# The first tile's routing in four parts of two heads each, with an opening in another order

### Which function is being tuned?

```python
def peer(h, w_q, sub_keys, expert_u, expert_v):
    q = (t @ w_q).reshape(T, PEER_HEADS, 2, PEER_DHALF)          # 8 heads
    s = jnp.einsum('thpd,hpnd->thpn', q, sub_keys)               # 128 keys per half
    ts, ti = lax.top_k(s, PEER_TOPK)                             # 16 of each half
    cand_s = (ts[:, :, 0, :, None] + ts[:, :, 1, None, :]).reshape(T, PEER_HEADS, PEER_TOPK * PEER_TOPK)
    cand_i = (ti[:, :, 0, :, None] * PEER_NKEYS + ti[:, :, 1, None, :]).reshape(T, PEER_HEADS, PEER_TOPK * PEER_TOPK)
    best_s, best_j = lax.top_k(cand_s, PEER_TOPK)                # 16 of the 256 pairs
    ids = jnp.take_along_axis(cand_i, best_j, axis=-1)
    gates = jax.nn.softmax(best_s.astype(jnp.float32), axis=-1).astype(h.dtype)
    ...
        act = jax.nn.gelu(jnp.einsum('td,thkd->thk', xb, expert_u[idb]), approximate=False)
        return jnp.einsum('thk,thkd->td', gtb * act, expert_v[idb])
```

### What does the change do?

The first tile's expert numbers, softmax, gelu, coefficients and v rows are handled in four quarters (two heads, 32 picks each). A v transfer of the first tile now brings 32 picks of each of four tokens, so that a quarter's v rows need that quarter alone. VectorE takes u rows of one quarter while it routes the next pair, and the routing of pairs 1 to 3 lies in the first ticks of item 0, beside the mixer of item 1. Of the first tile's 128 v transfers 120 are now issued in the ticks of item 0 (96 before). Four things change ahead of the routing: the x load is issued first, on ScalarE's queue, and `w_out`, `w_q` and the keys wait for the last part of `w_in`; a square root on an unused tile is run by ScalarE at the start and after the silu; the 31 products of one channel chunk are summed by GpSimd in a tree of five adds instead of 31 TensorE products with the identity (62 instructions); three of the output projection's eight chunks are moved ahead of the matmul for the mean. The core of the diff:

```diff
-EARLY = {ROUTE + 5: (0, 12), ROUTE + 8: (12, 24)}
-TAKEN = 24
+QUARTERS = 4
+GELU_AT = (4, 6, 14, 25)
+U_QUARTERS = [8] * 4 + [16] * 2 + [5, 5, 2, 2, 2, 2, 7, 7] + [4] + [3] * 8 + [2, 2]
+V_QUARTERS = [0] * 5 + [32] + [0] + [4, 6, 6, 6, 6, 2, 2] + [0] + [1, 1, 1, 2, 1, 1, 1, 1, 1, 2, 3, 3] + [2] * 4 + [3] * 10 + [0]
+PARKED = 3
...
-V_FIRST = [0] * 8 + [11, 17, 12, 12, 8, 5, 5, 3, 3, 3, 8, 3, 3, 3, 3, 3, 11, 11, 4] + [9] * 12 + [0, 0, 1]
...
-V_OWN = {0: V_FIRST, 1: V_CONV, 3: V_LIGHT, 4: V_ALONE, 5: V_SHORT, 6: V_LIGHT, 7: V_ALONE, 8: V_SHORT}
-
-U_END = [8, 26, 26, 26, 8, 26, 26, 8, 26, 26]
+V_OWN = {0: V_QUARTERS, 1: V_CONV, 3: V_LIGHT, 4: V_ALONE, 5: V_SHORT, 6: V_LIGHT, 7: V_ALONE, 8: V_SHORT}
+
+U_END = [25, 26, 26, 26, 8, 26, 26, 8, 26, 26]
...
-V_PLAN = {0: [(10, 42, 0, 0, 96)], 1: [(0, 25, 0, 96, 128), (29, 42, 1, 0, 56)],
+
+V_PLAN = {0: [(0, 42, 0, 0, sum(V_QUARTERS))], 1: [(0, 25, 0, sum(V_QUARTERS), 128), (29, 42, 1, 0, 56)],
...
+    def opening():
+        first, second = ([key for tick in ticks for key in u_at(0, tick)] for ticks in (range(4), range(4, 6)))
+        some = [key for tick in range(6) for key in v_at(0, tick)]
+        return first[:-PARKED - 1] + merged(first[-PARKED - 1:], some[:PARKED]) + merged(second, some[PARKED:])
+
+    FETCHES = opening() + [key for n in range(ITEMS + 1) for tick in range(0 if n else 6, TICKS)
+                           for key in merged(u_at(n, tick), v_at(n, tick))]
...
-            load_x(0)
             load_params()
-            load_keys()
             load_w_pool(0)
+            sp.wait_ge(s_win[3], 16)
             load_w_out(0)
             load_w_q(0)
+            load_keys()
             for tick in range(TICKS):
...
+            def first_conv():
+
+                pool.wait_ge(s_p2, 1)
+                left = HC + 1
+                while left > 2:
+                    half = (left + 1) // 2
+                    nc.gpsimd.tensor_tensor(prod[:, 0:left - half, :], prod[:, 0:left - half, :],
+                                            prod[:, half:left, :], ALU.add).then_inc(s_p2, 1)
+                    left = half
+                    pool.wait_ge(s_p2, 1 + len([h for h in (16, 8, 4, 2) if h >= left]))
+                nc.gpsimd.tensor_tensor(zc[:, CC - 1, :], prod[:, 0, :], prod[:, 1, :], ALU.add).then_inc(s_c2, 1)
+
             nc.gpsimd.memset(w_pool[:, :, :], 0.0).then_inc(s_wpz, 1)
...
@@ -605,10 +650,11 @@
                         pool.wait_ge(s_ids, routed(m, i // SPICK))
                     table, index = eu, ids[:, i:i + 1]
                 else:
-                    if i == 0:
-                        pool.wait_ge(s_idsT, m + 1)
-                    a, b = place(m, i)
-                    t = per_band(m) * a + b
+                    if m == 0 and i % LS == 0:
+                        pool.wait_ge(s_idsT, upto(0, i // LS))
+                    elif i == 0:
+                        pool.wait_ge(s_idsT, upto(m))
...
+            def exponents(m, part):
+                act.wait_ge(s_e, upto(m, part))
+                logit = best[:, columns(m, part)]
+                nc.scalar.activation(logit, logit, ACT.Exp).then_inc(s_exp, 1)
+
+            def gelu_of(n, part=0):
+                cols = columns(n, part)
+                done(act, ("u", n, cols.stop - 1))
+                nc.scalar.activation(dots[:, cols], dots[:, cols], ACT.Gelu).then_inc(s_gelu, 1)
...
+            def keep_quarter(part):
+                act.wait_ge(s_cturn, upto(0, part))
+                nc.scalar.copy(coefT[:, 0, LS * part:LS * (part + 1)], coef_turned[part]).then_inc(s_cT, 1)
+
+            def keep_scores():
+                act.wait_ge(s_sc2, 1)
+                act.wait_ge(s_k1st, 16)
+                nc.scalar.copy(x_out[:, :], psB[:, :]).then_inc(s_sck, 1)
+
+            def lay_out_quarter(g):
+                part, g4 = divmod(g, LS // GROUP)
+                act.wait_ge(s_cT, upto(0, part))
+                if g >= 2:
+                    done(act, ("v", 0, GROUP * (g - 1) - 1))
+                for q in range(COPIES):
+                    r = slice(q * LS, (q + 1) * LS)
+                    dst = laid_off(q)[r, g % 2 * GROUP:(g % 2 + 1) * GROUP].rearrange("p (b a) -> p b a", a=4)
+                    src = coefT[r, 0, LS * part:LS * (part + 1)].rearrange("p (a b) -> p b a", a=4)
+                    step(nc.scalar.copy(dst, src[:, 2 * g4:2 * g4 + 2, :]))
+                settle()
+                act.sem_inc(s_strip, 1)
...
-                for k in range(HC + 1):
+                step(nc.scalar.activation(prod[:, 0, :], zbuf[:, CC - 1, 0:P], ACT.Identity,
+                                          bias=chan[:, 0, CC - 1, BIAS:BIAS + 1], scale=chan[:, 0, CC - 1, 0:1]))
...
+            def root_table():
+                nc.scalar.activation(junk[:, :], eps[:, :], ACT.Sqrt)
 
...
                         .then_inc(s_qT, 1)
 
+            act.dma_start(xb[:, :], x_source(0)).then_inc(s_x, 16)
             for j in range(4):
                 act.dma_start(w_in[:, 2 * j:2 * j + 2, :],
                               A["w_in"][0, 2 * j * P:(2 * j + 2) * P, :].rearrange("(c p) n -> p c n", p=P))\
                     .then_inc(s_win[j], 16)
             act.wait_ge(s_ones, 1)
+            root_table()
             for tick in range(SCORES):
                 mixer(0, tick)
                 if tick == GATE_SIGMOID:
                     first_products()
+                if tick == SILU:
+                    root_table()
                 if tick == NORM2:
                     keep_keys()
             first_queries()
-            mixer(0, FINISH)
+            keep_scores()
+            exponents(0, 0)
             for n in range(ITEMS + 2):
                 for tick in range(TICKS):
+                    if (n, tick) == (0, 3):
+                        exponents(0, 1)
+                    if (n, tick) == (0, 5):
+                        exponents(0, 2)
...
+            def turn_quarter(out, in_, part):
+                for q in range(COPIES):
+                    last = nc.tensor.matmul(out[q * LS:(q + 1) * LS, :], in_[:, SPICK * part:SPICK * (part + 1)],
+                                            ident[:, :].rearrange("p (j q) -> p q j", q=COPIES)[:, q, :],
+                                            start=True, stop=True)
+                return last
+
+            def turn_quarter_ids(part):
+                pe.wait_ge(s_idf, upto(0, part))
+                turn_quarter(ids_turned[part], idf[0], part).then_inc(s_iT, 1)
+
+            def turn_quarter_coefficients(part):
+                pe.wait_ge(s_coef, upto(0, part))
+                if part == 1:
+                    pe.wait_ge(s_idsT, upto(0, 2))
+                turn_quarter(coef_turned[part], coef, part).then_inc(s_cturn, 1)
 
...
-            def first_conv():
-                pe.wait_ge(s_p2, 1)
-                for k in range(HC + 1):
-                    last = nc.tensor.matmul(p_c2, ident[:, :], prod[:, k, :], start=k == 0, stop=k == HC)
-                last.then_inc(s_c2, 1)
...
             params()
+            taps()
             pe.wait_ge(s_ones, 1)
             for _ in mixer(0, TURN_X):
                 pass
@@ -1085,30 +1202,37 @@
                     pass
             for _ in mixer(0, POOL_MIX):
                 pass
-            first_conv()
             pe.wait_ge(s_yc, 1)
             pe.wait_ge(s_yp, 1)
             project_out(0, 0, True, False)
-            for _ in mixer(0, MEAN):
+            project_out(0, 1, False, False)
+            for _ in mixer(0, OUT_B):
                 pass
-            project_out(0, 1, False, False)
-            for tick in (VAR, OUT_B, OUT_C):
+            pe.wait_ge(s_c2, 1)
+            for tick in (MEAN, VAR, OUT_C):
                 for _ in mixer(0, tick):
                     pass
             turn_keys()
             for _ in mixer(0, TURN_X1):
                 pass
             first_queries()
-            for _ in mixer(0, FINISH):
-                pass
+            turn_quarter_ids(0)
             for n in range(ITEMS + 1):
                 for tick in range(TICKS):
+                    if (n, tick) == (0, 5):
+                        turn_quarter_ids(1)
+                    if (n, tick) == (0, 6):
+                        turn_quarter_ids(2)
+                        turn_quarter_ids(3)
+                    for part in range(QUARTERS):
+                        if (n, tick) == (0, GELU_AT[part] + (part == 0)):
+                            turn_quarter_coefficients(part)
                     for v in ended(n, tick, TURN):
                         turn_coefficients(v)
                     if tick == TURN_H and n + 1 < ITEMS:
                         turn_h(n + 1)
                     tokens = v_at(n, tick)
...
+            def turned_quarter(part):
+                dve.wait_ge(s_iT, upto(0, part))
+                chain(nc.vector.tensor_scalar(idsT[:, 0, LS * part:LS * (part + 1)], ids_turned[part],
```

(127 more changed lines are left out.)

67 lines of the change are left out of this document (35 added, 32 removed).

### What did one profiled run look like?

How to read it: one execution, slowest core, us unless ns; L and a number is a source line. 1 busy time by engine, 2 the same in 40 slices (tenths; PEclk the granted TensorE clock), 3 DMA queues, 4 the chain that set the end, 5 groups by cost and what they waited for, 6 DMA issues and landing times.

```text
span 3111.2 us, 23586 instructions
## 1 busy us (share of the span) xinstructions
PE 2181.8 (70%) x7198; PEld 754.7 (24%) x7198; DVE 2165.7 (70%) x5644; ACT 268.7 (9%) x515; POOL 2048.1 (66%) x2184
## 2 busy tenths in 40 slices
PE   7231797558877975488976376858997638675599
PEld 6211222222222221122322121312332212110122
DVE  4899478996777786727279997883718999646500
ACT  2110110100001000010100100101011010000000
POOL 0357467767677775666767677777676767767675
PEclk9665898779998988799988688969998868887799
DMA  6589899999999999999999999999999999999998
GB/s 246 198 315 409 313 371 409 410 410 409 381 409 410 400 410 411 402 403 388 408 374 391 395 401 408 410 401 410 388 410 363 405 392 409 410 401 410 402 410 343
DMA packets 331690, 1201.35 MB, mean 386 GB/s; under 512 B 40995, under 2 KB 41387, under 8 KB 329515
## 3 DMA queue, kind: packets, MB, share of 16 engines
q0 software_dynamic: 313344, 1140.99, 93.1%
q1 hardware_dynamic: 17130, 49.94, 4.2%
q10 hardware_dynamic: 1088, 8.91, 0.7%
HBM read 1188.82 MB, written 10.87 MB: 386 GB/s over the span
## 4 chain that ended last, share of the span: by engine, by line
PE 29%; DMA 22%; POOL 21%; DVE 19%; issue 8%; ACT 1%; ACTq 0%; DVEq 0%; POOLq 0%
POOL rows L617 21%; PE acc L1013 19%; DMA rows<-in_expert_v,idsT 17%; DVE rows L1461 9%; DMA rows<-in_expert_u,ids 3%; PE psA L828 2%; DVE psB L1189 2%; PE psB L956 2%; PE psA L881 2%; PE psB L864 1%; DMA w_in_sb<-in_w_in 1%; DVE work L1276 1%; DVE work L1269 1%; DVE work L1266 1%; DVE work L1310 1%
## 5 line engine op out<-in xcount | busy, mean ns | idle before, releaser
L1013 PE MATMUL acc<-rows,strip 128*32 128x512 f32 x4352 | 1411.9, 639 | 430.2 <-DMA rows<-in_expert_v,idsT 402.7
L1461 DVE CUSTOM_DVE_ANT_0 rows<-rows,psH 128x1024 f32<-128x1024 f32 x1088 | 1288.2, 1218 | 290.6 <-DMA rows<-in_expert_u,ids 268.6
L617 POOL DMA_INDIRECT rows<-in_expert_u,ids x1088 | 1020.0, 938 | 570.4 <-issue 300.3
L617 POOL DMA_INDIRECT rows<-in_expert_v,idsT x1088 | 1027.0, 944 | 469.7 <-issue 302.6
L1013 PEld LDWEIGHTS acc<-rows,strip 128*32 128x32 f32 x4352 | 337.7, 114 | 1412.4 <-issue 739.7
L1189 DVE SCALAR_TENSOR_TENSOR psB<-zbuf,chan,psB 128x128 f32<-128x128 f32 (+1 forms) x841 | 201.8, 328 | 1.7 <-DVE work L1212 1.2
L828 PE MATMUL psA<-w_out_sb,hT 128*128 128x512 f32 x320 | 164.9, 661 | 53.9 <-ACTq L694 38.5
L1468 DVE TENSOR_TENSOR x_out<-acc,x_out 128x1024 f32<-128x1024 f32 x10 | 12.2, 1222 | 238.7 <-PE acc L1013 238.3
L864 PE MATMUL psB<-w_in_sb,hT 128*128 128x512 f32 x288 | 140.6, 638 | 48.5 <-DVE hT L1170 48.5
L956 PE MATMUL psB<-w_q_sb,hT 128*128 128x512 f32 x288 | 140.5, 637 | 33.0 <-DVE hT L1170 33.0
L881 PE MATMUL psA<-w_in_sb,hT 128*128 128x512 f32 x288 | 131.5, 604 | 0.0
(11 more groups left out here) (185 smaller groups left out, 1334.9 us busy)
## 6 DMA issues: line engine op xcount, KB each, us to landing
rows<-in_expert_u,ids POOLq DMA_INDIRECT x1088, 11.6
rows<-in_expert_v,idsT POOLq DMA_INDIRECT x1088, 10.5
w_in_sb<-in_w_in ACTq DMA_DIRECT2D x4, 2176.0 KB, 18.1
w_in_sb<-in_w_in SPq DMA_DIRECT2D x4, 2176.0 KB, 23.4
w_out_sb<-in_w_out SPq DMA_DIRECT2D x2, 4096.0 KB, 18.5
w_q_sb<-in_w_q SPq DMA_DIRECT2D x2, 4096.0 KB, 24.1
x_out<-x_mid SPq DMA_DIRECT2D x10, 512.0 KB
x_mid<-x_mix SPq DMA_DIRECT2D x8, 512.0 KB, 6.7
```

Source lines behind the costliest of these rows:

```text
L617: nc.gpsimd.indirect_dma_start(out=rows[:, j, :], out_offset=None, in_=table[:, :], in_offset=bass.IndirectOffsetOnAxis(ap=index, axis=0))\
L1013: last = nc.tensor.matmul(acc[LS * a:LS * (a + 1), half:half + 512], strip[:, first:first + LS], rows[:, at % RING, half:half + 512], star ...
L1461: nc.vector.tensor_tensor_reduce(rows[:, j, :], rows[:, j, :], psH[:, :], 1.0, 0.0, ALU.mult, ALU.add, dots[:, r:r + 1]).then_inc(s_free[j ...
```

### How long did it take before?

| what | value |
|---|---|
| time, median of 3 | 3112.04 us |
| the profiled execution: its time / its span | 3113.27 / 3111.2 us |
| busy share PE, DVE, ACT, POOL | 70%, 70%, 9%, 66% |
| moved by DMA, mean rate | 1201.35 MB, 386 GB/s |
| share of 16 DMA engines, queue of the indirect transfers | 93.1% |
| mean granted TensorE clock | 0.853 |

### Faster or slower?

Run time stayed within half a per cent, up by 0.18%.

The change did not pay: 3117.84 us (median of 40 runs) against 3112.7 us before (40 runs), ratio 1.0018 with a 95% interval of 1.0013 to 1.0022. The forecast was 3070 us. The profiled execution spans 3114.2 us (before 3111.2).

A forecast was written before the change was run, and what follows sets the result against it. It took transfers as the limit from 400 us on, so gains come from an earlier start and fewer holes before: 3112 - 7 - 35 = 3070 us, range 3052 to 3094 us.

The forecast's parts named there:

- The start comes about 7 us earlier: Opening, up to the first indirect transfer (106.81 us before): the stream of transfers was to start about 7 us earlier.
- Chunks 5 and 6 move ahead of the mean, 3.4 us: Output projection before the first transfer: eight of its 24 matmuls move ahead of the mean, estimated gain 3.4 us.
- 2 us for the weights coming first: Opening: 2 us of the earlier start were counted for the weights coming first.
- The table load and the convolution, 1.28 and 1 us: Opening: second root table load leaves the chain, 1.28 us; convolution leaves TensorE, 6.92 us there, only 1 us counted.
- 13.39 and 17.60 us without an issue, and 14 us from 340 to 400 us; of these 45 us I expect 35 back: Stream before 400 us: holes while VectorE routed pairs, and idle VectorE from 340 to 400; quarters regain 35 of 45 us.
- From 400 us to the end the transfers are the limit: Stage after 400 us: DMA share 1.01 at 399 GB/s, 1990 transfers in 2711 us; the change moves no byte there.
- The named way to slower (a blocked order of transfers, 3125 us): GpSimd's fixed order: waiting v transfers stop u transfers; start 5 us later, two holes 4 us longer each; slower, chance 0.08.

### Why was the prediction wrong?

The time was forecast at 3070 us, 42 us faster; it came out at 3117.84 us, 5 us slower. Two things made the outcome. One line of the new opening, the six transpositions of the tap parameters ahead of the first projection, starts the stream of transfers late, which costs 14.2 us (measured alone in the kernel before: 3113.0 to 3127.22 us; taken out of the kernel after: 3117.84 to 3101.73 us). And the quarters, which lead by 53 us at the 200th transfer, keep about 9 us of it to the end (3127.22 us for the kernel before with that line moved, 3117.84 us for the kernel after, two kernels whose first transfers go out at the same time in their profiles). 14.2 us lost and 9.4 us kept make the 5 us by construction. Measured apart from that, the kernel after with the transpositions in their old place takes 3101.73 us, 11.3 us less than the kernel before. Against the forecast the start is off by some 21 us and the gain from the holes by some 26 us.

- **"The start comes about 7 us earlier": wrong, and its sign decided the outcome.** (Its four terms, 3.4, 1.28, 1 and 2 us, add to 7.7.) It came 14.3 us later, at 121.07 us instead of 106.81. The prediction did not price the move of the parameter transpositions ahead of the first projection, although it was in the diff. TensorE stood 22.05 us before six matmuls of 0.85 us, for a transfer of 4.5 KB that was issued at 9.19 us and landed 21.99 us later, while 8.9 MB of weights were moving. The Trainium skill says in "DMA: Bandwidth & Descriptors", section "Issuing engines are not separate DMA queues", that transfers of all issuing engines end up on the same 16 DMA engines and interleave. The trace agrees in so far as another queue gave the small transfer no way past: it landed at 31.18 us, and the last of the weights, issued at 3.1 us on ScalarE's queue, 26.3 us after its issue. Whether the two interleaved, and whether the small transfer waited for the weights, for the parameters ahead of it on its own queue or for the report of its completion, no run here tells.
- **"Chunks 5 and 6 move ahead of the mean, 3.4 us": not there, and in the traces a loss.** I took time out of the 10.32 us of the output projection as if all of it were on the path for its own sake. Before, those matmuls ran while VectorE and ScalarE worked on the layer norm. Moved ahead (chunk 1 with them), the four chunks in front of the mean take 8.83 us. VectorE works beside them for the first 3.7 us and then waits 5.80 us for the mean (1.15 us before), and TensorE later waits 3.15 us in the layer norm. With the three chunks and the transpositions put back, the stretch from the first chunk to the residual sum was 1.4 to 2.5 us shorter in the profiles; the times (3101.73 us with the transpositions alone put back, 3101.53 us with both) do not resolve it.
- **"2 us for the weights coming first": not there.** The last quarter of the first projection began at 28.84 us before, and at 29.37 us with the new order of transfers and the taps put back: the weights landed no sooner. With the transpositions and chunks put back the first transfer comes at 107.50 us, so the rest of the new opening shows no gain on 106.81 us.
- **The table load and the convolution, 1.28 and 1 us: the first was there, the second was spent on a slower TensorE.** With the same two things put back, the stretch from the residual sum to the first transfer took 29.2 us against 30.5 us before, the table load's 1.3 us. But the convolution's 62 matmuls had kept TensorE busy up to the output projection. Without them it stood idle for 4.35 us, and its granted clock over the next matmuls was 0.57 to 0.61, most of it at the lower level (0.5, 1.2 GHz), where it had been 1.00 (2.4 GHz). The mean itself began no earlier (62.85 us, 62.65 before), because VectorE's own part of the convolution ends at 62.65 us, and from there to the residual sum the path took 15.5 us instead of 13.6. (The kernel after shows the same idle time and a clock of 0.56 behind it; no run puts the convolution alone back.) Windows from the mean to the second matmuls of the layer norm (the third number from the right is the granted clock), before and with transpositions and chunks put back:

```profile
62.65:65.80 3.15, 3.15 (x18) 2.19 (x18) 0.56 (x1) 1.60 (x2) 0.00 (x0) 1.00 0.00 0
...
62.85:67.20 4.35, 4.35 (x11) 2.68 (x12) 0.56 (x1) 1.80 (x2) 0.00 (x0) 0.57 0.00 0
```

- **"13.39 and 17.60 us without an issue, and 14 us from 340 to 400 us; of these 45 us I expect 35 back": right where I looked, wrong at the end.** The early holes shrank to 8.59 us and the stretch from 340 to 400 us filled up. What failed is the step from a hole filled to time gained. The prediction took each filled hole as time, and VectorE's idle time from 340 to 400 us as room. The rows below, of the windows and of VectorE's waits, both from the first transfer to the first operation of the third tile's convolution, show the limit. Without quarters (the kernel before with the transpositions moved ahead):

```profile
121.08:549.70 428.62, 218.42 (x738) 79.93 (x736) 352.38 (x939) 32.29 (x57) 274.34 (x292) 0.75 0.92 354
...
DVE work L1263 <- PE psA L982: 28.6, 1, 28.6
DVE work L1414 <- ACT work L686: 12.4, 1, 12.4
DVE x_mix L1432 <- PE psA L828: 11.1, 1, 11.1
...
DVE rows L1461 <- DMA rows<-in_expert_u,ids: 4.4, 4, 1.3
```

With quarters, the kernel after:

```profile
121.07:549.71 428.64, 278.41 (x870) 88.26 (x869) 355.98 (x959) 52.48 (x122) 291.66 (x309) 0.86 0.95 375
...
DVE rows L1626 <- DMA rows<-in_expert_u,ids: 32.7, 26, 4.9
DVE work L1387 <- PE psA L1104: 21.5, 1, 21.5
```

In those rows VectorE (the third busy time: 352.38 and 355.98 us) does the first tile's u rows, the second tile's mixer and routing and the second tile's first u rows, and takes 428.6 us for it in both kernels. It lost 52 us waiting for TensorE (28.6 of them for the second tile's scores) and ScalarE before; now it waits 32.7 us for u rows, which stand behind v rows in the one order of transfers, and 21.5 us for scores. Its idle time (428.6 less the busy time: 76.2 and 72.7 us) changed its cause more than its size. VectorE takes the second tile's u rows only behind that routing, and so the transfers that were ahead ran into a full ring: 20.70 us while VectorE routed the second tile. Of these, 5.8 us were six v rows' buffers behind a transposition in TensorE's order: with the last v rows placed ahead of it the hole shrank to 14.91 us and the time to 3112.15 us.

Why that routing came no earlier shows in its first operation on VectorE and in TensorE's waits for v rows. Without quarters, then the kernel after (operation; TensorE's wait from 310.3 to 420.9 us):

```profile
416.00 0.89 DVE L1263 MAX8 work<-psB 128x8 f32<-128x128 f32 x4 [28.57 <-PE psA L982]
...
420.89 0.89 DVE L1387 MAX8 work<-psB 128x8 f32<-128x128 f32 x4 [21.48 <-PE psA L1104]
PE acc L1138 <- DMA rows<-in_expert_v,idsT: 27.7, 15, 4.4
```

The routing began 294.9 us after the first transfer without quarters and 299.8 us with them. The v rows that filled the early stretch stand among the second tile's matmuls in TensorE's order, and TensorE waited 27.7 us for them to land ahead of the scores; without quarters it waited for no v row there (for VectorE instead, 18.1 and 13.7 us). With 24 fewer v rows in item 0 it waited 12.1 us for them, and the routing began 279.2 us after the first transfer. The prediction counted what a v row fills, and of what it holds up only the transfers behind it.

- **What was not in the sum: v rows are a fixed stock.** They are the rows that TensorE can take while VectorE is busy with other work, and the first tile has 128 of them. The change uses 120 in item 0 instead of 96, so 8 instead of 32 are left for the third tile's convolution on VectorE, and there the stream stood for 15.91 and 3.42 us. With 24 of the rows kept for that stretch those holes closed and the third tile's convolution began 414.8 us after the first transfer (538.70 - 123.90) instead of 428.6, but the kernel then had fewer rows to fill the early stretch, where it lost 9.3 us by the 256th transfer, and took 3113.78 us: 4 us better of some 19.
- **"From 400 us to the end the transfers are the limit" hid the stretch from 450 to 600 us.** Over 2711 us the DMA share of 1.01 is an average; after the change the window from 400 to 3114 us still reads 1.00, though the new holes in it make 40 us.
- **The named way to slower (a blocked order of transfers, 3125 us)** had a late start in it, but put it on GpSimd's adds. They ran from 58.37 us, 8.84 us for four and 0.46 us for the fifth, and ended 13 us before the matmuls of the mean (80.98 us).

Open: the two other orders of v rows and the old place of the transpositions were not tried together, so how much of the 53 us a better order could keep is not known.

### What carries over to other kernels?

In an engine that works in order, moving a small step forward moves its wait forward too: before moving it, find out when its input lands, not how long it takes. A hole in the stream of the busiest resource is worth its time only if the engine that consumes the stream gets through its own work earlier; compare how long that engine needs from a fixed start to a fixed later point. Work that fills gaps is a stock: taking more of it early has to be set against the gap that it filled later.

### What was not expected of the hardware?

A 4.5 KB load that was issued at 9.19 us, with 8.9 MB of weights issued earlier on another queue, landed 21.99 us later; the gain parameters, issued by 3.1 us on the same queue, had landed when TensorE began with them at 8.80 us. Issuing the other large loads only after the weights did not bring the weights in sooner (last quarter of the projection at 29.37 us, 28.84 us before). In the traces, work taken off TensorE slowed what followed it: after 4.35 us without matmuls the output projection's matmuls of 0.59 us took up to 1.06 us at first, at a granted clock of 0.56 from 72.16 to 76.00 us, where before it was 1.00.
